# Prompts' pooling behind the scan, four orders of loads and chains changed, and GpSimd adding the prompts' gated out projection

### Which function is being tuned?

```python
h  = layer_norm(x) * (1 + mod1) + mod0
u_a, u_b, g_a, g_b = split(h @ w_in + b_in)          # 1024, 512, 1024, 1024
v  = gelu(s5_forward(u_a) + s5_backward(u_a))        # 64 groups of 16 channels, 64 complex states
v  = v * sigmoid(v @ w_glu + b_glu)
ya = v @ w_proj_a
yb = (pool_mix(u_b) @ w_pool * pool_scale) @ w_proj_b    # centred means over 2, 4, 8, 16 tokens
tm = (sigmoid(g_a) * ya + sigmoid(g_b) * yb) @ w_out + b_out
x  = layer_norm(alpha * x + mod2 * tm) * ln1_g + ln1_b
h2 = layer_norm(x) * (1 + mod4) + mod3
f  = square(relu(h2 @ w_mlp1 + b_mlp1)) @ w_mlp2 + b_mlp2     # 4096 wide inside
x  = layer_norm(alpha * x + mod5 * f) * ln2_g + ln2_b
```

### What does the change do?

It makes these edits.

1. The prompts' ub products stand between the groups of Y, the pooling between the groups of the latents' Z; VectorE evicts ub after the scan, no longer inside it.
2. The last three kernel blocks (w0) are multiplied, and the copies and stores on ScalarE that belong to them made, earlier; GpSimd gathers three of the eight kernel blocks before its last two g blocks. The store of W0R to DRAM comes after the stores of v; half of v is loaded ahead of the weight tile ada 6.
3. The two sigmoid products (ga, gb) of each projection come ahead of pa, and the wait for the gated v stands behind them.
4. GpSimd adds the prompts' gated out projection to their rows, as it did for the latents, and the chain J of the prompts goes one step later (J_LAG); the bias rows are added at other places between the weight loads.
5. During the latents' projections the chain J takes five steps, the rest after the last projection.
6. The latents' Y begins at step 3 of w2 (Y_AT).

The order of PSUM banks follows the new order of work; that part of the diff is left out.

```diff
-Y_AT = 5
+Y_AT = 3
...
-J_LAG = (0, 1)
+J_LAG = (1, 1)
...
         e.wait_ge(g_step, 64)
         for gb in range(4):
             load_y(0, gb)
-        e.wait_ge(w0_in, 1024)
-        ld(dr.w0, W0R[:], w0_out)
         for gb in range(8):
             if gb + 4 < 8:
                 load_y(0, gb + 4)
             if gb >= 4:
                 load_z(gb - 4)
             store_v(0, gb)
+        e.wait_ge(w0_in, 1024)
+        ld(dr.w0, W0R[:], w0_out)
         for gb in range(4, 8):
             load_z(gb)
         e.wait_ge(*full_at("Y", 0, 15))
@@ -766,11 +770,17 @@
                 e.dma_start(out=wpool[:].rearrange("p a b -> p (a b)"), in_=dr.w_pool[0]).then_inc(identb_band_in, 16)
             if sub == 11:
                 load_to(9)
-        e.wait_ge(*free_at("A", 1, 15))
-        for blk in range(8):
+            if sub == 13:
+                e.wait_ge(*free_at("A", 1, 15))
+                for blk in range(3):
+                    gather(blk)
+        for blk in range(3, 8):
             gather(blk)
+        load_to(tile_no[0, "glu", 1] + 1)
+        for gb in range(4):
+            load_v(gb)
         load_to(tile_no["ada", 6] + 1)
-        for gb in range(8):
+        for gb in range(4, 8):
             load_v(gb)
 
...
+        def add_out(hf, lo, hi):
+
+            for tb in range(lo, hi):
+                for w in range(2):
+                    e.wait_ge(*free_at("out", hf, 2 * tb + w))
+                e.wait_ge(xa1_made, 8 * hf + tb + 1)
+                e.tensor_tensor(out=xj[hf][tb][:], in0=xj[hf][tb][:], in1=tmpr[hf][tb % 2][:], op=ALU.add).then_inc(r_made, 1)
+
         row = 0
         for i in range(tile_no["ada", 6] + 1, tile_no[0, "w2", 7] + 1):
             load_to(i + 1)
-            for key, steps in (((0, "pb", 2), (4, 5)), ((0, "pb", 3), (8, 9)), (("ada", 9), (11, 12)), ((0, "out", 0), (14, 15))):
+            for key, steps in (((0, "pb", 2), (4, 5)), ((0, "pb", 3), (8, 9, 10, 11)), ((0, "out", 1), (13, 14))):
                 if i == tile_no[key]:
                     for step in steps:
                         e.wait_ge(mg_step, step)
                         add_bias(0, xj, gb1, 0, gb1_in, 16, xa1_made, row, row + 1)
                         row += 1
+            if i == tile_no["ada", 10]:
+                add_out(0, 0, 5)
+            if i == tile_no[0, "w1", 5]:
+                add_out(0, 5, 8)
             if i == tile_no[0, "w2", 3]:
                 add_bias(0, xf, gb2, 1, g2_in, 32, xa2_made, 0, 8)
         load_to(tile_no[1, "out", 1] + 1)
         add_bias(1, xj, gb1, 0, gb1_in, 32, xa1_made, 0, 8)
 
-        def add_out(lo, hi):
-
-            for tb in range(lo, hi):
-                for w in range(2):
-                    e.wait_ge(*free_at("out", 1, 2 * tb + w))
-                e.wait_ge(xa1_made, 8 + tb + 1)
-                e.tensor_tensor(out=xj[1][tb][:], in0=xj[1][tb][:], in1=tmpr[1][tb % 2][:], op=ALU.add).then_inc(r_made, 1)
-
-        add_out(0, 2)
+        add_out(1, 0, 2)
         load_to(tile_no[1, "w1", 0] + 1)
-        add_out(2, 4)
+        add_out(1, 2, 4)
         load_to(tile_no[1, "w1", 4] + 1)
-        add_out(4, 8)
+        add_out(1, 4, 8)
...
@@ -1025,23 +1039,25 @@
         e.wait_ge(wz_made, 16)
         transposes("A", 1, 0, xs[1], (ln_done["A"], 8))
         w0(4)
+        w0(5)
         transposes("A", 1, 1, xs[1], (ln_done["A"], 12))
         for ct in range(3):
             ua(1, ct)
-        w0(5)
+        w0(6)
         for ct in range(3, 6):
             ua(1, ct)
-        w0(6)
+        w0(7)
         for ct in range(6, 8):
             ua(1, ct)
-        w0(7)
-        ub(0, hT[0], 0, 8)
-        pooling(0)
         ada2(0)
         ada2(1)
-        y(0, 0, 8)
+        for gb in range(8):
+            y(0, gb, gb + 1)
+            ub(0, hT[0], gb, gb + 1)
         for gb in range(8):
             z(1, gb)
+            pooling(0, gb, gb + 1)
+        pooling(0, 8, 9)
...
                         for k in range(8):
                             t = e.matmul(b[:], lhsT=wv[:, k, 128 * mm:128 * mm + 128], rhs=chunked(vT[hf][:, k, :], th), start=(k == 0), stop=(k == 7))
                         filled(t, "glu", hf, 8 * w + 2 * mm + th)
-            e.wait_ge(vg_made, 16 * hf + 16)
             if hf == 0:
...
                 wpb = weight_view((hf, "pb", w), 4)
                 ms, ts = slice(128 * mm, 128 * mm + 128), slice(512 * th, 512 * th + 512)
                 dense("proj", hf, 4 * p, wga, ms, h, ts)
+                dense("proj", hf, 4 * p + 2, wgb, ms, h, ts)
+                if p == 0:
+                    e.wait_ge(vg_made, 16 * hf + 16)
                 dense("proj", hf, 4 * p + 1, wpa, ms, vgT[hf], ts)
-                dense("proj", hf, 4 * p + 2, wgb, ms, h, ts)
                 dense("proj", hf, 4 * p + 3, wpb, ms, (pbT[0], pbT2)[hf], ts, 4)
...
             normed("A", 1, q % 8, xsl[XSLOT[q]])
         wy(8)
         wy(9)
+        kern(4)
+        keep_p(0)
         for q in range(14, 16):
             sd("A", 1, q % 8)
-        kern(4)
         for q in range(14, 16):
             normed("A", 1, q % 8, xsl[XSLOT[q]])
-        keep_p(0)
         wy(10)
-        modulated("A", 1, 1, hT[1], sc1p, sh1)
         keep_p(1)
         wy(11)
+        kern(5)
+        modulated("A", 1, 1, hT[1], sc1p, sh1)
         ua(1, 0)
         keep_p(2)
+        wy(12)
         ua(1, 1)
-        wy(12)
         ua(1, 2)
-        kern(5)
+        wy(13)
+        kern(6)
         keep_p(3)
         ua(1, 3)
-        wy(13)
+        wy(14)
         ua(1, 4)
         ua(1, 5)
+        wy(15)
+        kern(7)
         keep_p(4)
-        kern(6)
-        wy(14)
         ua(1, 6)
-        wy(15)
         ua(1, 7)
-        kern(7)
         keep_p(5)
         keep_p(6)
-        pooling(0)
         keep_p(7)
         y(0)
-        for j in range(0, 32, 2):
-            z_out(1, j)
+        for gb in range(8):
+            for j in range(4 * gb, 4 * gb + 4, 2):
+                z_out(1, j)
+            pooling(0, gb, gb + 1)
+        pooling(0, 8, 9)
...
                     e.wait_ge(*free_at("proj", hf, 4 * p - 1))
                 evicted(e.activation(out=sig[hf][1][:], in_=b[:], func=AF.Sigmoid, bias=binT[:, 20 + m:21 + m], scale=1.0), "proj", hf, 4 * p + 2)
                 keep(("proj", p))
-                if hf == 1 and p >= 9:
+                if hf == 1 and 9 <= p < 14:
                     j_step(p - 9)
-            for s in range(7 * hf, begin[7] + lag + 4):
+            for s in range(5 * hf, begin[7] + lag + 4):
                 j_step(s)
...
@@ -1708,20 +1727,13 @@
         scan_p_steps(0, 1)
         for q in range(8, 14):
             scales("A", 1, q % 8)
-        scan_p_steps(1, 4)
+        scan_p_steps(1, 6)
         ln_stats(14)
         ln_stats(15)
-        scan_p_steps(4, 5)
+        scan_p_steps(6, 7)
         scales("A", 1, 6)
         scales("A", 1, 7)
-        scan_p_steps(5, 20)
-        e.wait_ge(hs_out, 16)
-        ub(0, 0, 3)
-        scan_p_steps(20, 22)
-        ub(0, 3, 6)
-        scan_p_steps(22, 24)
-        ub(0, 6, 8)
-        scan_p_steps(24, 32)
+        scan_p_steps(7, 32)
         ada2(0)
         ada2(1)
...
         gates(0)
+        e.wait_ge(hs_out, 16)
+        ub(0, 0, 8)
         for j in range(1, 32, 2):
             z_out(1, j)
...
+        e.wait_ge(w0_out, 16)
         for hf in range(2):
...
@@ -1804,11 +1819,6 @@
                         c = slice(512 * w, 512 * w + 512)
                         b = got("out", hf, 2 * tb + w)
                         evicted(e.tensor_tensor(out=tr[:, c], in0=b[:], in1=gate1[hf][:, c], op=ALU.mult), "out", hf, 2 * tb + w)
-                    if hf == 0:
-                        e.wait_ge(*free_at("out", hf, 2 * tb))
-                        e.wait_ge(*free_at("out", hf, 2 * tb + 1))
-                        e.wait_ge(xa1_made, 8 * hf + tb + 1)
-                        e.tensor_tensor(out=xj[hf][tb][:], in0=xj[hf][tb][:], in1=tr[:], op=ALU.add).then_inc(r_made, 1)
                 if s - lag in begin:
...
-                elif p >= 8:
+                elif 8 <= p < 13:
                     if p == 8:
                         e.wait_ge(g1_in, 32)
                     j_step(p - 8)
...
-            for s in range(8 * hf, begin[7] + lag + 4):
+            for s in range(5 * hf, begin[7] + lag + 4):
```

More of the change, by code:

```diff
@@ L199, in z, with pooling @@
         use("Z", 0, 4 * gb, 4 * gb + 4)
-    def pooling(hf):
-        for it in range(9):
+    def pooling(hf, lo=0, hi=9):
+        for it in range(lo, hi):
             if it < 8:
@@ L240, in bank_order @@
     pair("w0", 4)
+    pair("w0", 5)
     use("A", 1, 8, 16)
     ua(1, 0, 3)
-    pair("w0", 5)
+    pair("w0", 6)
     ua(1, 3, 6)
-    pair("w0", 6)
+    pair("w0", 7)
     ua(1, 6, 8)
-    pair("w0", 7)
-    use("ub", 0, 0, 8)
-    pooling(0)
     use("ada2", 0, 0, 2)
     banks, turn = (0, 1, 2, 3, 4, 5, 6, 7), 0
-    use("Y", 0, 0, 16)
-    use("Z", 1, 0, 32)
+    for gb in range(8):
+        use("Y", 0, 2 * gb, 2 * gb + 2)
```

(8 more changed lines are left out.)

### Where does the old version spend its time?

The page is one execution under the profiler, slowest core; times in us unless marked ns, Lnnn a source line. Parts: engine busy times, 40 slices in busy tenths (PEclk is TensorE's granted clock), DMA queues, the critical chain, the costliest instruction groups (busy, mean ns, idle before and its releaser), DMA issues.

```text
span 1325.5 us, 20596 instructions; the slowest of 8 cores (1301.2 to 1325.5 us)
## 1 busy us (share of the span) xinstructions
PE 1051.0 (79%) x6666; PEld 542.7 (41%) x6666; DVE 770.7 (58%) x1452; ACT 507.7 (38%) x719; POOL 297.7 (22%) x308
## 2 busy tenths in 40 slices
PE   0287528837699997767998989968999798999994
PEld 0254424425554443234443444523444344444441
DVE  7895368580265886977777601447347661361166
ACT  3274457452343231137887011216214475430000
POOL 2464654940100331000001500001044110032000
PEclk9987768965589998988999989978999889999997
DMA  9945757699966767754935385699945615734515
GB/s 204 190 105 131 200 108 178 111 233 190 284 127 142 129 111 157 154 130 103 200 69 122 86 149 142 144 220 223 202 127 86 137 65 144 126 64 112 96 32 95
DMA packets 90729, 186.51 MB, mean 141 GB/s; under 512 B 48320, under 2 KB 54272, under 8 KB 82176
## 3 DMA queue, kind: packets, MB, share of 16 engines
q0 software_dynamic: 15936, 78.42, 35.6%
q1 hardware_dynamic: 58528, 93.20, 25.5%
q10 hardware_dynamic: 16160, 13.57, 3.2%
HBM read 219.29 MB, written 40.08 MB: 196 GB/s over the span
## 4 chain that ended last, share of the span: by engine, by line
PE 49%; DVE 24%; DMA 10%; issue 9%; ACT 4%; ACTq 1%; SPq 1%; DVEq 1%; POOLq 0%
PE psum L852 22%; PE psum L1145 10%; PE psum L1134 4%; PE psum L1062 3%; PE psum L1079 3%; DMA v<-YgP 2%; PE psum L846 2%; DVE RS L1760 2%; DVE T1S L1756 2%; DVE T1S L1753 2%; DMA vT<-v 2%; DMA s5wS<-u 2%; DVE psum L1702 1%; DVE T2S L1754 1%; DVE T1P L1699 1%
## 5 line engine op out<-in xcount | busy, mean ns | idle before, releaser
L852 PE MATMUL psum<-h2T,wring 128*128 128x512 bf16 x1024 | 224.6, 382 | 6.5 <-ACT h2T L1183 6.5
L1145 PE MATMUL psum<-wring,hid 128*128 128x512 bf16 x768 | 171.9, 386 | 6.7 <-ACT hid L1401 4.2
L852 PEld LDWEIGHTS psum<-h2T,wring 128*128 128x128 bf16 x1024 | 100.6, 99 | 129.6 <-issue 11.4
L1145 PEld LDWEIGHTS psum<-wring,hid 128*128 128x128 bf16 x768 | 75.5, 99 | 100.2 <-issue 14.1
L1414 ACT ACTIVATE rl<-psum,bias 128x512 f32<-128x512 f32 x128 | 87.3, 684 | 70.5 <-PE psum L852 65.1
L1888 DVE TENSOR_TENSOR rl<-psum,gate 128x512 f32<-128x512 f32 x32 | 22.1, 691 | 152.4 <-PE psum L1145 131.0
L852 PE MATMUL psum<-hTP,wring 128*128 128x512 bf16 x384 | 94.5, 395 | 5.0 <-DVE vgT L1789 2.4
L708 POOL DMA_DIRECT2D wring<-w x32 | 17.1, 535 | 348.3 <-PE psum L852 236.7
L1876 DVE TENSOR_TENSOR hid<-rl 128x512 bf16<-128x512 f32 x48 | 41.8, 883 | 58.0 <-ACT rl L1414 58.0
L1062 PE MATMUL psum<-vT,wring 128*128 128x512 bf16 x256 | 58.6, 393 | 10.4 <-DMA vT<-v 10.4
L1645 DVE CAST ZS<-psum 128x512 bf16<-128x512 f32 x24 | 16.4, 690 | 85.1 <-PE psum L917 85.1
(11 more groups left out here) (228 smaller groups left out, 2017.4 us busy)
## 6 DMA issues: line engine op xcount, KB each, us to landing
wring<-w POOLq DMA_DIRECT2D x32, 1024.0 KB, 10.1
wring<-w_ada POOLq DMA_DIRECT2D x12, 1024.0 KB, 16.5
xsl<-xin SPq DMA_DIRECT2D x16, 512.0 KB, 9.6
xj<-xin SPq DMA_DIRECT2D x128, 64.0 KB, 2.4
x1s<-xj SPq DMA_DIRECT2D x16, 512.0 KB, 5.5
xf<-x1s SPq DMA_DIRECT2D x16, 512.0 KB, 8.2
yout<-xf SPq DMA_DIRECT2D x128, 64.0 KB, 11.1
wy<-WYb ACTq DMA_DIRECT2D x16, 256.0 KB, 3.7
```

The lines of the kernel that those rows point to most:

```text
L852: t = e.matmul(b[:], lhsT=wv[:, k, cols], rhs=rhs[:, k, ts], start=(k == 0), stop=(k == nk - 1))
L1145: t = e.matmul(b[:], lhsT=hid[:, 8 * ks + k, tb * 128:(tb + 1) * 128], rhs=wv[:, k, :], start=(ks == 0 and k == 0), stop=(ks == 3 and k == 7))
```

### What were the times without the change?

| | |
|---|---|
| time, median of 3 runs | 1315.83 us |
| the profiled execution's own time | 1326.6 us |
| its span (slowest core) | 1325.5 us |
| spans of the eight cores | 1301.2 to 1325.5 us |
| granted TensorE clock, mean by core | 0.891 to 0.901 of full speed |
| busy: PE, DVE, ACT, POOL | 79%, 58%, 38%, 22% |
| chain that ended last: PE, DVE, DMA, issue | 49%, 24%, 10%, 9% |

### What was expected?

TensorE and the waits interrupting it were taken as the bound: 29 us from four waits, 8 from the prompts' scan and 7 from residual adds make 44, less some 8 given back; predicted 1280 us, range 1262 to 1304.

### What happened to the run time?

The edit hardly moved the run time (-0.37%).

The changed kernel takes 1313.21 us against 1317.84 us (medians), a ratio of 0.9963 with an interval of 0.995 to 0.9976: faster by 0.4%, far less than the 1280 us that were forecast.

A forecast was written before the change was run, and what follows sets the result against it.

The forecast's parts named there:

- the 9 us of vT: Before the latents' GLU: starting the latents' Y two steps earlier takes about 9 of the 10.4 us wait for vT.
- I count what the change takes off single waits: Whole kernel: outside its waits TensorE runs close to full, so gains on single waits are summed; four named ones give 29 us.
- The 8 us that the forecast kept for transfers that meet sooner: Whole kernel: loads and stores that now meet sooner give back some 8 of the 44 us summed.
- The second w_out tile: Wait of TensorE for this tile: bias rows added elsewhere let w_out be asked for earlier, removing all 9 us.
- The prompts' scan: Stops 10.0 us for pooling input, with eight evictions inside; Y can start up to 15 us sooner, 8 kept.
- The residual adds on GpSimd: Between prompts' out projection and MLP: eight adds leave VectorE, 9.8 us, less about 3 for added lag: 7.
- Three chain steps held back: Before the latents' later out tiles: takes 7 of the 9.3 us wait for the merged tiles.
- Projections that need no gated v: At the latents' first projection: two such projections cover 4 of the 5.3 us wait for the gated v.
- The strongest way to the other side: Not faster by 2% (within 2%: 0.28): DMA holds Y and Z, pooling adds 8 us, chain steps return; about 1296 us.

### Why was the prediction wrong?

The forecast was 1280 us, 36 us of gain; measured were 4.6 us (1317.84 to 1313.21). The main cause: by bringing TensorE forward more than VectorE's scan, the change let eight bias adds on GpSimd, which it doesn't touch, run three scan steps too early. Each of them holds one scan operation for some 2.25 us in place of 0.29, so step 124 of the scan's 128 comes late. ScalarE copies that step's states before it makes the last squares that the prompts' second MLP product reads, and the product waits 26.3 us for them (4.2 before). With nothing changed but a wait that keeps those adds behind the scan, the changed kernel takes 1298.7 us, 14.5 us less, which is nearly half of what it lacked; the same wait in the kernel before changes nothing (ratio 1.0008). The rest of the shortfall is terms that were sized too high, the 9 us of vT first of all, and what the prompts' and the latents' MLP lost; both stand below.

The step that failed is "I count what the change takes off single waits": the forecast added up the waits that would go and gave no engine's lead over another a price. Sums of waits assume that every stage behind moves forward alike. TensorE's first MLP product ended 27 us sooner, the scan's rest started 22 us sooner, because it begins only when VectorE has finished the prompts' residual chain (0.6 us behind its last operation in the changed kernel's trace); and adds triggered by TensorE's progress moved with TensorE. The 8 us that the forecast kept for transfers that meet sooner was a reserve in the wrong place: the clash that cost most was between two engines, not between loads.

Term by term:

- **Waits on the way to the prompts' MLP: right, and small.** The second w_out tile (9.0 us) no longer waits; the out projection's last product gained 9.2 us more than its first. The prompts' scan (up to 15 us counted, half kept, 8) let Y start 24.6 us sooner, of which 5.2 reached the GLU (2.7 against the trace of the kernel before with the bias adds held), since Z now waits 28.0 us for loads issued together with the store of W0R and five weight tiles. That the DMA engines would hold this stage was the right reason to halve the term.
- **The residual adds on GpSimd (7 us counted): right by themselves, and harmful in the whole.** From the out projection's last product to the first MLP product the kernel won 12 us. But with these adds put back on VectorE, and the added lag step taken out, the changed kernel takes some 1302 us, 11 us less than with them: TensorE is then late enough, by 9.6 us, for the bias adds to meet only the scan's last steps. With the bias adds out of the way, GpSimd's part was worth some 5 us (1298.7 against 1303.7, with overlapping intervals), and 3.3 us in the traces: less than 7, because the scan and not TensorE sets the start of the second product.
- **Y two steps earlier (9 us of the wait for vT): wrong.** Y does end earlier, but vT is loaded into memory that the second MLP product reads until its step 12, and is asked for when that step ends; asked for some 4 us earlier against the product's end, the loads then took 2 us longer to land (25.3 us, 23.0 before). The wait was 10.4 us and is 10.5 on the slowest cores, 7.0 and 5.8 in the mean. With the bias adds held and Y put back at step 5 the kernel takes the same time (ratio 0.9836 against 0.9847).
- **Three chain steps held back (7 us): mis-sized.** The wait for the merged tiles fell from 9.3 to 4.6 us, the stretch of the latents' out projection by 4.9 (means), and 2.6 of that came back at the transposes before the latents' MLP (6.5 to 9.1 us): 2.3 net, and with the bias adds held, by the same reading, 0.6.
- **Projections that need no gated v (4 us): a little more.** From the latents' GLU to their projections took 35.3 us and takes 29.0, but 2.3 us of wait for the gated v stand behind the two products now; up to the first out product it is 91.8 and 86.6, a gain of 5.2. The same edit works on the prompts, whose stretch from GLU to out projection fell from 131.5 to 127.9: 3.6 us that the forecast didn't count.

The strongest way to the other side, some 1296 us, was named with the DMA engines, the pooling and the chain as its reasons; all three did show in part, but the 16 us that decided (26.3 to 10.4 us of wait) lay elsewhere. The other terms don't simply add up either. With the bias adds held and against the trace of the kernel before with that wait (an execution of 1319.4 us), the change is worth 26 us at the start of the prompts' first MLP product; 8 of them go in that product and in the wait for the scan behind it, 2 in the second product; 8 come in the latents' projections and out projection, and 6 go again from the transposes to the end. That leaves 18 us (1300.3 to 1282.2), and the times show 19. These sizes are read from single traces; only vT's was tried on the chip by itself, and what the latents' MLP loses stays without a shown cause.

The Trainium skill bears on the collision: "SBUF — State Buffer" says, in the section "Who interferes with whom", that a `tensor_tensor` of VectorE with both inputs in SBUF contends with GpSimd's reads, and, in its summary of rules for kernel authors, that the one which issues second blocks fully until the first is done. The trace agrees: 0.29 us alone, 2.25 beside an add of 2.36 us. That the loser is held for a whole add and not slowed in proportion is what makes a short operation eight times as long. I had not asked, before the prediction, which GpSimd work would come to lie beside which chain of VectorE.

### What carries over to other kernels?

Before adding up removed waits, list what is triggered by the engine that gets faster, and see what that work will then lie beside; a piece that is harmless at the end of a chain can be harmful three steps earlier. Long element-wise adds on GpSimd belong behind, or ahead of, a serial chain of short two-input operations on VectorE: one wait on the chain's end was worth 14.5 us here. And a wait ends with its last condition: before a producer is started earlier, look whether the consumer's memory is free any sooner.

### What did the hardware show beyond what was expected?

GpSimd's adds themselves are hardly slowed by the clash: eight take 18.86 us beside the scan and 18.48 us behind it, so VectorE pays for nearly all of it. And not every operation of VectorE is held. In the changed kernel's out projection, GpSimd's and VectorE's timelines:

```profile
502.47 2.35 POOL L798 TENSOR_TENSOR xj<-xj,tmpr 128x1024 f32<-128x1024 f32 x1 [1.10 <-DVE tmpr L1821]
505.92 2.35 POOL L798 TENSOR_TENSOR xj<-xj,tmpr 128x1024 f32<-128x1024 f32 x1 [1.11 <-DVE tmpr L1821]
```

```profile
503.83 0.69 DVE L1821 TENSOR_TENSOR tmpr<-psum,gate 128x512 f32<-128x512 f32 x1
...
507.29 2.06 DVE L1562 SCALAR_TENSOR_TENSOR xj<-xj,lnsJ,ln 128x1024 f32<-128x1024 f32 x1
509.46 1.28 DVE L1564 SCALAR_TENSOR_TENSOR xj<-xj,lnsJ,ln 128x1024 f32<-128x1024 f32 x1
```

The product with the gate reads PSUM and takes its usual 0.69 us inside an add (502.47 to 504.82). The next add runs from 505.92 to 508.27, and the affine step that falls into it, with two inputs in SBUF, takes 2.06 us in place of 1.28. So an add that left VectorE still cost its chain 0.8 us where the two met here.

The gap also cost TensorE its clock. Windows of the changed kernel (columns as above):

```profile
681.00:691.00 10.00, 5.66 (x27) 2.33 (x24) 7.67 (x30) 7.51 (x13) 0.00 (x0) 1.00 0.30 73
691.00:710.00 19.00, 0.00 (x0) 0.00 (x0) 18.27 (x10) 2.64 (x5) 18.68 (x8) 0.52 0.18 72
710.00:720.00 10.00, 7.00 (x19) 2.61 (x20) 4.93 (x18) 2.69 (x3) 0.69 (x2) 0.55 0.79 173
```

TensorE's last product ends at 686.7 us. While TensorE stands, the granted clock falls to the lower of its two levels, 1.2 GHz, for nearly all of the stretch (0.52 of full speed), and the first 10 us of the product that follows run at 0.55; before the stretch it was at 1.00.
